# Two more pairs in a ring of raw weight pieces, in places that come free late

### Which function is being tuned?

```python
def reference(x, ...):            # x: 1 x 1024 x 1024, float32
    h = x
    # layer 0: pooling mixer
    h = h + pool_mixer(rms_norm(h, norm_mix_g[0]), pool_w[0], pool_scale[0])
    h = h + sq_relu_mlp(rms_norm(h, norm_mlp_g[0]), w_up[0], w_down[0])
    # one shared K/V, read by layer 1
    k_band, v_band = shared_kv(h, norm_kv_g, w_kv, b_kv)
    # layer 1: attention over a window of 2 chunks of 64 tokens
    h = h + window_attention(rms_norm(h, norm_mix_g[1]), k_band, v_band, w_q[0], b_q[0],
                             sinks[0], w_o[0], b_o[0], rel_bias)
    h = h + sq_relu_mlp(rms_norm(h, norm_mlp_g[1]), w_up[1], w_down[1])
    return rms_norm(h, norm_f_g)

def sq_relu_mlp(xn, w_up, w_down):   # 1024 -> 4096 -> 1024
    u = jax.nn.relu(xn @ w_up)
    return (u * u) @ w_down
```

### What was edited?

Two pairs, each 128 x 2 x 1024 float32, join the ring late. Transfer index 41 (the 42nd, pieces 82 and 83) goes to `raw_layer1`, behind the second layer's tiles, in memory that the first layer's `sq0` holds until piece 63 is multiplied; it waits for `multiplied` >= `K0`. Transfer index 47 (the 48th, pieces 94 and 95) goes to `raw_query`, in the memory of `q_acts`, and waits for `multiplied` >= `V` (74), when the query projection is over. From index 41 on the ring has 6 pairs, from 47 on 7. The other transfers take the pairs in the order in which they were filled.

```diff
--- before.py
+++ after.py
@@ -66,6 +66,31 @@
 PIECES = DOWN1 + FC
 
 
+LATE = (41, 47)
+
+
+def raw_slots():
+
+    slots, free = [], list(range(RAW // 2))
+    for j in range(PIECES // 2):
+        slots.append(RAW // 2 + LATE.index(j) if j in LATE else free.pop(0))
+        free.append(slots[j])
+    return slots
+
+
+SLOTS = raw_slots()
+
+
+def last_in_slot(j):
+
+    return max((i for i in range(j) if SLOTS[i] == SLOTS[j]), default=None)
+
+
+def uses_of_slot(j):
+
+    return SLOTS[:j + 1].count(SLOTS[j])
+
+
 LAST = (slice(0, HB), slice(HB, HB + HB // 2), slice(HB + HB // 2, D))
 
 FINAL = (slice(0, 640), slice(640, D))
@@ -133,7 +158,9 @@
         hT = sb("hT", [P, DC, L0])
         h = sb("h", [P, D])
         acts = sb("acts", [P, DC, 2 * L0], F32R)
-        q_acts = sb("q_acts", [P, DC, 2 * TOK], F32R)
+        with ExitStack() as queries:
+            q_acts = queries.enter_context(nc.sbuf_tensor("q_acts", [P, DC, 2 * TOK], F32R))
+        raw_query = sb("raw_query", [P, 2, PIECE])
         tmp_a, tmp_s = sb("tmp_a", [P, 2, HB]), sb("tmp_s", [P, 2, HB])
         squares = sb("squares", [P, 2, L0])
         square_sum = sb("square_sum", [P, L0])
@@ -180,6 +207,7 @@
             sq1 = sb_layer1("sq1", [P, FC, 2 * TOK], F32R)
             gf_row, bv_row = sb_layer1("gf_row", [P, D]), sb_layer1("bv_row", [P, KV_D])
             bias_first = sb_layer1("bias_first", [P, N_HEADS // 2, CHUNK])
+            raw_layer1 = sb_layer1("raw_layer1", [P, 2, PIECE])
         sq0 = sb("sq0", [P, FC, 2 * L0], F32R)
 
         acts1 = acts[:, :, :].rearrange("p c n -> p (c n)")[:, 0:DC * 2 * TOK].rearrange(
@@ -205,6 +233,12 @@
         H3_T = 4
         DOWN_OUT = (banks[:, 2, :], banks[:, 3, 0:HB // 2], banks[:, 7, 0:HB // 2])
 
+        def raw_pair(j):
+            slot = SLOTS[j]
+            if slot < RAW // 2:
+                return raw[:, 2 * slot:2 * slot + 2, :]
+            return (raw_layer1, raw_query)[slot - RAW // 2][:, :, :]
+
         def pool_bank(c):
             return (4 + c) % 8
 
@@ -231,7 +265,7 @@
         cols_in_sem, pool_w_in_sem, xT_full, xT_copied = (
             sem(n) for n in ("cols_in", "pool_w_in", "xT_full", "xT_copied"))
         rel_in, ident_in_sem, bv_in, gf_in = (sem(n) for n in ("rel_in", "ident_in", "bv_in", "gf_in"))
-        raw_in = [sem(f"raw_in{i}") for i in range(RAW // 2)]
+        raw_in = [sem(f"raw_in{i}") for i in range(RAW // 2 + len(LATE))]
         w_hi, w_lo = sem("w_hi"), sem("w_lo")
         multiplied = sem("multiplied")
         zeros_set, consts_set, x_squared, x_var_done, x_rstd_done = (
@@ -282,11 +316,14 @@
             sp.dma_start(cols[:, :], cols_in).then_inc(cols_in_sem, 16)
             sp.dma_start(pool_w[:, :, :], pool_w_in).then_inc(pool_w_in_sem, 16)
             for j in range(PIECES // 2):
-                slot = j % (RAW // 2)
-                if 2 * j >= RAW:
-                    sp.wait_ge(w_lo, 2 * j + 2 - RAW)
-                sp.dma_start(raw[:, 2 * slot:2 * slot + 2, :], weights[j].rearrange(
-                    "p (e n) -> p e n", e=2)).then_inc(raw_in[slot], 16)
+                if j == LATE[0]:
+                    sp.wait_ge(multiplied, K0)
+                elif j == LATE[1]:
+                    sp.wait_ge(multiplied, V)
+                elif j >= RAW // 2:
+                    sp.wait_ge(w_lo, 2 * last_in_slot(j) + 2)
+                sp.dma_start(raw_pair(j), weights[j].rearrange(
+                    "p (e n) -> p e n", e=2)).then_inc(raw_in[SLOTS[j]], 16)
             for e in (1, 0):
                 sp.wait_ge(final_done[e], 1)
                 sp.dma_start(out[:, FINAL[e]], h[:, FINAL[e]]).then_inc(out_done, 16)
@@ -340,8 +377,8 @@
                 if p >= SPLIT:
                     act.wait_ge(multiplied, p - SPLIT + 1)
                 j = p // 2
-                act.wait_ge(raw_in[j % (RAW // 2)], 16 * (j // (RAW // 2) + 1))
-                act.activation(split[:, p % SPLIT, 0, :], raw[:, p % RAW, :], ACT.Copy).then_inc(w_hi, 1)
+                act.wait_ge(raw_in[SLOTS[j]], 16 * uses_of_slot(j))
+                act.activation(split[:, p % SPLIT, 0, :], raw_pair(j)[:, p % 2, :], ACT.Copy).then_inc(w_hi, 1)
 
 
             for t in range(2):
@@ -940,7 +977,7 @@
                 if p >= PIECES:
                     return
                 dve.wait_ge(w_hi, p + 1)
-                dve.tensor_tensor(split[:, p % SPLIT, 1, :], raw[:, p % RAW, :],
+                dve.tensor_tensor(split[:, p % SPLIT, 1, :], raw_pair(p // 2)[:, p % 2, :],
                                   split[:, p % SPLIT, 0, :].bitcast(F32), ALU.subtract).then_inc(w_lo, 1)
 
             dve.memset(zeros, 0.0).then_inc(zeros_set, 1)
```

### What did one profiled run look like?

How to read it: one execution, slowest core, us unless ns; L and a number is a source line. 1 busy time by engine, 2 the same in 40 slices (tenths; PEclk the granted TensorE clock), 3 DMA queues, 4 the chain that set the end, 5 groups by cost and what they waited for, 6 DMA issues and landing times.

```text
span 317.7 us, 4978 instructions; the slowest of 8 cores (310.3 to 317.7 us)
## 1 busy us (share of the span) xinstructions
PE 306.2 (96%) x1896; PEld 280.9 (88%) x1896; DVE 250.8 (79%) x341; ACT 219.0 (69%) x347; POOL 8.3 (3%) x23
## 2 busy tenths in 40 slices
PE   5899999999999999999999999999999999999992
PEld 3899999999999999999999888778888878989972
DVE  0159899999999768687666889788997887887864
ACT  3455777877667465756556588797998988757552
POOL 3000000110000000000002000000000000000000
PEclk9999999999999999999999999999999999999998
DMA  6996989799998877666755876076899999999801
GB/s 170 325 332 220 303 267 279 265 210 304 343 336 298 274 261 263 203 211 248 259 190 216 241 263 241 25 255 252 279 307 336 342 341 348 345 336 350 315 12 66
DMA packets 12519, 82.84 MB, mean 261 GB/s; under 512 B 1584, under 2 KB 2080, under 8 KB 2896
## 3 DMA queue, kind: packets, MB, share of 16 engines
q1 hardware_dynamic: 11888, 80.54, 74.6%
q0 software_dynamic: 608, 1.99, 3.4%
HBM read 81.21 MB, written 1.31 MB: 260 GB/s over the span
## 4 chain that ended last, share of the span: by engine, by line
PE 53%; issue 41%; DMA 2%; DVE 1%; ACT 0%; SPq 0%; POOL 0%; POOLq 0%
PE banks L621 28%; PE banks L628 18%; DMA x<-in_x_tok 2%; PE banks L600 2%; PE banks L612 1%; PE banks L683 1%; DVE acts L962 1%; PE banks L691 1%; PE banks L693 1%; PE banks L692 1%; PE banks L589 1%; PE banks L684 0%; DVE hT L968 0%; POOL rstd L327 0%; ACT h L570 0%
## 5 line engine op out<-in xcount | busy, mean ns | idle before, releaser
L943 DVE TENSOR_TENSOR split<-raw,split 128x1024 fp32r<-128x1024 f32 x148 | 176.8, 1222 | 32.8 <-ACT split L344 32.4
L344 ACT ACTIVATE split<-raw 128x1024 fp32r<-128x1024 f32 x148 | 151.4, 1052 | 42.2 <-PE banks L628 27.1
L621 PE MATMUL banks<-sq,split 128*128 128x384 f32 x256 | 50.9, 341 | 0.0
L621 PE MATMUL banks<-acts,split 128*128 128x384 f32 x256 | 50.8, 340 | 0.1
L621 PEld LDWEIGHTS banks<-acts,split 128*128 128x128 f32 x256 | 43.6, 189 | 0.8 <-DVE acts L962 0.5
L621 PEld LDWEIGHTS banks<-sq,split 128*128 128x128 f32 x256 | 43.5, 189 | 0.0
L628 PE MATMUL banks<-sq,split 128*128 128x192 f32 x256 | 33.1, 272 | 0.0
L628 PEld LDWEIGHTS banks<-sq,split 128*128 128x128 f32 x256 | 33.1, 191 | 0.0
L628 PEld LDWEIGHTS banks<-acts,split 128*128 128x128 f32 x256 | 32.6, 191 | 0.0
L628 PE MATMUL banks<-acts,split 128*128 128x192 f32 x256 | 32.6, 271 | 0.0
L691 PE MATMUL banks<-split,sq 128*128 128x256 f32 (+1 forms) x96 | 30.9, 322 | 0.5 <-DVE split L943 0.5
(11 more groups left out here) (143 smaller groups left out, 347.4 us busy)
## 6 DMA issues: line engine op xcount, KB each, us to landing
raw<-in_weights SPq DMA_DIRECT2D x74, 1024.0 KB, 8.2
pool_w<-in_pool_w SPq DMA_DIRECT2D x1, 1024.0 KB, 10.5
x<-in_x_tok SPq DMA_DIRECT2D x2, 448.0 KB, 5.4
diag_dram<-diag POOLq DMA_DIRECT2D x1, 768.0 KB, 11.1
bias<-diag_dram POOLq DMA_DIRECT2D x2, 256.0 KB, 12.3
gf_row<-in_norm_f_g POOLq DMA_DIRECT2D x1, 512.0 KB, 7.8
bands<-in_bands SPq DMA_DIRECT2D x2, 168.0 KB, 7.8
out_y<-h SPq DMA_DIRECT2D x1, 320.0 KB, 2.5
```

The lines of the kernel that those rows point to most:

```text
L344: act.activation(split[:, p % SPLIT, 0, :], raw[:, p % RAW, :], ACT.Copy).then_inc(w_hi, 1)
L621: pe.matmul(dst[:, 0:2 * L0], hi[:, c, :], moving[:, c, :], start=first and c == 0, stop=False)
L943: dve.tensor_tensor(split[:, p % SPLIT, 1, :], raw[:, p % RAW, :], split[:, p % SPLIT, 0, :].bitcast(F32), ALU.subtract).then_inc(w_lo, 1)
```

### How long did it take before?

| what | value |
|---|---|
| median of 3 runs | 320.03 us (319.11 to 320.5) |
| the profiled execution: span of the slowest core, core 0 | 317.7 us |
| spans of the 8 cores | 310.3 to 317.7 us |
| TensorE busy | 306.2 us, 96% |
| VectorE busy | 250.8 us, 79% |
| ScalarE busy | 219.0 us, 69% |
| weight transfers | 74 of 1 MB, median 8.2 us from issue to landing |
| HBM read over the span | 81.21 MB |
| granted TensorE clock, core 0 | 0.995 |

### What was expected?

The prediction took TensorE to bound the kernel nearly everywhere; 1.2 us of late-trio excess vanishing, plus possible tenths from ScalarE, were summed as 320.03 - 1.3 = 318.7 us, with a range of 317.2 to 320.3 us.

### Faster or slower?

Run time went down by 0.66%.

With the two pairs the kernel takes 317.51 us (median of 6 executions, 317.09 to 318.14) against 320.17 us of the kernel before (median of 6, among them the three executions known before). The ratio is 0.9934, with a 95% interval of 0.9911 to 0.9957: a gain of 0.66%, 2.1 us (1.4 to 2.8), clear of zero.

The account below looks back on a forecast made before the run.

Parts of the forecast that it names:

- TensorE bounds the kernel, and only the lead of the transfers can move the end: Nearly everywhere TensorE bounds; with the weight stream at full rate from about 230 to 300 us, only transfer lead can move.
- The last transfers land some 6 us earlier: End of the weight stream, about 301 to 302 us: two pairs, 2 MB at 340 GB/s, bring it about 6 us forward.
- the two unsaturated stretches: 195 to 205 and 221 to 227 us: about 8.9 and 2.3 us of idle transfer time should take up both pairs.
- The excess of the last trios of matmuls: End of the down projection: trios start 1.31, 1.14 and 0.79 us apart against 0.69 unhindered; the 1.2 us excess should vanish.
- a few tenths from a ScalarE held up less: Between 255 and 263 us: ScalarE less often held up may add a few tenths of a us.
- The sum, 320.03 - 1.3 = 318.7 us: Whole kernel: a gain of 1.3 us from fewer late pieces, with everything behind the last matmul unchanged.
- The likeliest outcome in the prediction: Whole kernel: within 0.5% had chance 0.49, against 0.43 for faster and 0.08 for slower by over 0.5%.
- The way to the other side: 195 to 205 us: moved transfers slow attention by 5%, with a stall behind; 321.8 us if the end gave nothing.

### Why was the prediction right, and where two of its steps missed?

The main cause is this: before, the weight stream ran at its full rate to the end and delivered the last pieces later than TensorE could use them, and the added pairs let the transfers start earlier, so that no piece is late any more. The control shows it: with both pairs in place but each transfer held to its old wait, the kernel stood at 0.9983 (0.9962 to 1.0004) of the kernel before, and either pair alone, timed beside it, at 0.991; the change itself had measured 0.9934 (0.9911 to 0.9957) before these runs.

**TensorE bounds the kernel, and only the lead of the transfers can move the end.** Right. After the change all eight cores need 137.16 to 137.18 us from the key projection to the last matmul; before it was 137.2 to 138.8 us. The gain is capped there, however early the transfers are: with both pairs the last piece is split into its two parts 5.0 to 6.6 us before TensorE, at its own pace, needs it (133.5 us behind the start of the key projection).

**The last transfers land some 6 us earlier.** Right: the stream ended at 122.7 instead of 128.5 us behind the start of the key projection (medians of the cores), 5.8 us.

**Both pairs are taken up in the two unsaturated stretches, 195 to 205 and 221 to 227 us.** This step missed, though the total of two transfers came out. Between the slowest core before and the slowest after, the stream moved 2.2 MB more up to 227 us, and only 0.8 MB of them in these two stretches (46 to 120 GB/s in the first, 201 to 216 in the second); 0.5 MB came from 187 to 195 us (271 to 332 GB/s) and 0.9 MB from 205 to 221 us (263 to 317 GB/s). On cores with about the same start of the key projection the DMA share from 196 to 206 us was 0.06 before, 0.27 with both pairs, 0.27 with the pair of transfer 41 alone and 0.08 with that of transfer 47 alone, whose lead was won behind 206 us. Each transfer waits behind the one before it on SyncE, and transfer 46 needs a pair whose split comes behind the attention steps on VectorE. In the kernel after, the transfer into the query activations' place was issued at 204.69 us, right behind transfer 46, though the query projection had ended by 190 us.

**The excess of the last trios of matmuls (the three that multiply a half of a piece), 1.2 us, vanishes, plus a few tenths from a ScalarE held up less.** Right for the profiled execution, where the down projection on the slowest core fell from 46.9 to 45.6 us and the second layer's up projection from 47.8 to 47.4 us, together 1.7 us. The few tenths were 0.4 us, and the sum took only 0.1 us of them and came to 1.3 us.

**The sum, 320.03 - 1.3 = 318.7 us.** The sign is right and the measured 317.51 us lies in the range of 317.2 to 320.3 us, near its lower end, but the gain of 1.3 us is the mis-sized term: the comparison gives 2.1 us (1.4 to 2.8). The likeliest outcome in the prediction, a change within 0.5% (0.49), was not the one measured (0.66% faster, with an interval of 0.43 to 0.89%), though narrowly. The loss was read from one execution of one core, and it is not a constant of the kernel. In that execution the cores lost 0 to 1.65 us. With both pairs in place and the transfers held to the old waits, another execution had losses of 2.1 to 5.3 us, one with a single stop of TensorE of 2.39 us, and its stream ended at 131.1 instead of 128.5 us behind the start of the key projection. In the profile of the kernel after no core lost any, and the times point the same way: they spread over 1.05 us after, and over 2.3 us before, without the one execution at 340.61 us.

**The way to the other side, attention slowed by transfers in its stretch.** It did not happen. From the key projection to the second layer's up projection every core takes 44.10 to 44.12 us, after as before.

Which of the pairs counts was not part of the prediction. One is enough for the median: 317.94 us with the first alone and 318.01 us with the second alone, against 321.04 us. But with one pair the last split ends, on most cores, within 2 us of the 133.5 us at which it is needed (130.8 to 134.3 us over both kernels), and on one core 0.8 us past it, where TensorE lost 0.9 us. The second pair turns that into 5 us of slack. Whether it also moves the median stays open, as both pairs and one pair weren't timed side by side.

The dependence ends where the lateness does: taking away a pair from the kernel before (a ring of 4 from transfer 41 on) cost 3.5 us, adding one brought about 2.9 us, and a second finds hardly any lateness left. The Trainium skill says in "Perfetto Trace Analysis", section "Optimization Strategy", that a kernel may have several regimes, with another engine the most contended in each. This case agrees only in part. Before the change the DMA engines went from a share of 0.11 (195 to 205 us) to 0.97 to 1.02 in every window of 6 us from 233 to 299 us, but TensorE was busy for at least 5.9 of 6 us in each of these windows too, so the stream became a second limit beside TensorE and didn't take its place.

### What carries over to other kernels?

Where a saturated stream comes behind a stretch in which it idled for want of buffers, count the bytes that buffers can move into the idle stretch, and compare them with how late the last piece is; here the gain was the smaller of the two, and a buffer that came free only late (transfer 47 of 74) brought as much as one that came free at transfer 41, 318.01 against 317.94 us. Read lateness on all cores and, if possible, in several executions, as the core that bounds the kernel is the one with the worst of it, and one profile can show a mild case. A wait for data on a feeding engine (ScalarE's 11.9 us here) isn't a loss, unless something that the bounding engine needs stands behind it in program order, as the activations did in the kernel with one pair less, where TensorE's weight loads waited 6.2 us for ScalarE from 217 to 270 us.

### What did the runs show of the hardware?

**A core's stream speeds up when its neighbour's ends.** In the profile after, core 5 reached its key projection 4.7 us sooner behind its first instruction than core 4 (168.14 against 172.84 us). Windows of core 5, then of core 4; behind the length of the window stand the busy us (and count) of PE, PEld, DVE, ACT and POOL, then the granted clock, the DMA share and GB/s:

```profile
287.00:289.00 2.00, 2.00 (x14) 1.73 (x13) 1.89 (x2) 1.14 (x3) 0.00 (x0) 1.00 0.95 360
289.00:291.00 2.00, 2.00 (x16) 1.86 (x15) 1.39 (x2) 2.00 (x2) 0.00 (x0) 1.00 0.33 111
```

```profile
287.00:289.00 2.00, 2.00 (x16) 1.82 (x15) 1.59 (x3) 1.31 (x3) 0.00 (x0) 1.00 1.05 365
...
291.00:293.00 2.00, 2.00 (x17) 1.86 (x16) 0.78 (x2) 1.59 (x2) 0.00 (x0) 1.00 1.03 430
```

Core 4 goes from 365 to 430 GB/s once core 5 has fetched its last piece. Core 3 does the same, from 344 to 426 GB/s, when core 2 is done, while cores 0, 1, 6 and 7, whose neighbours still fetch, stay at 324 to 344 GB/s from 291 to 293 us. The kernel before shows it too: from 297 to 299 us cores 5 and 7 reach 426 and 410 GB/s, with cores 4 and 6 done at about 295 us, and these two are among the three cores that lost at most 0.11 us to late pieces. The DMA share stands near 1 in both cases, so a share of 1 did not mean that the engines moved as much as they can. The windows of each core count from its own first instruction, so that the two ends match is read with that reserve. The Trainium skill says in "HBM Reference", section "Specifications (TRN2)", that the two cores of a pair share their domain's bandwidth, with about 358 GB/s each when both stream and about 425 GB/s for a core alone; the traces show 430 and 426 GB/s for the two cores left alone, and 324 to 365 for the sharing cores in the windows named.

**A late stop can cost the clock as well.** On core 7 of the kernel with both pairs and each transfer held to its old wait, TensorE did almost nothing from 305 to 307.8 us (0.41 us of 2 us busy from 305 to 307). Its windows (columns as above; the last but two is the granted clock):

```profile
307.00:308.00 1.00, 0.20 (x1) 0.20 (x2) 1.00 (x2) 0.44 (x1) 0.00 (x0) 1.00 0.00 0
308.00:309.00 1.00, 0.83 (x4) 0.35 (x3) 0.89 (x1) 0.00 (x0) 0.00 (x0) 0.97 0.00 0
309.00:310.00 1.00, 1.00 (x3) 0.81 (x4) 0.00 (x0) 0.00 (x0) 0.00 (x0) 0.50 0.00 0
```

The clock fell to 0.50, which is 1.2 GHz, from about 309 to 312.3 us, behind the stop and while TensorE was already at work again. The starts of 256-column matmuls lay 0.21 us apart there, and 0.12 us once the clock was back at 1.00, that is 2.4 GHz. The other cores of that execution, whose longest stops were 1.57 us and less, kept a clock of 1.00 in the same stretch. In the kernel with one pair less two cores of one execution show the same: behind stops of 1.80 and 1.93 us near the end the clock stood at 0.50 for 3.4 us (core 5 from 307.4, core 7 from 304.2 us). But stops of 1.75, 2.02 and 1.80 us on its cores 0, 2 and 4, between 235 and 247 us, were followed by no such fall, so the length of the stop alone doesn't decide it. How often this adds to the loss was not measured.
